# Down projection of a two-layer decoder step: three of four groups in chunk pairs, seven products of halves on 12 or 14 K slots

**Profile.** The page is one execution under the profiler, slowest core; times in us unless marked ns, Lnnn a source line. Parts: engine busy times, 40 slices in busy tenths (PEclk is TensorE's granted clock), DMA queues, the critical chain, the costliest instruction groups (busy, mean ns, idle before and its releaser), DMA issues.

```text
span 2978.7 us, 53068 instructions; the slowest of 8 cores (2967.9 to 2978.7 us)
## 1 busy us (share of the span) xinstructions
PE 2895.2 (97%) x20174; PEld 1889.2 (63%) x20174; DVE 1759.3 (59%) x1957; ACT 907.7 (30%) x1478; POOL 266.1 (9%) x506
## 2 busy tenths in 40 slices
PE   5999999899999999999989999999999999999998
PEld 2555555577755677765545555556776557777655
DVE  4886435888821488862258653378886117888313
ACT  4212123254400255532222212233543004454103
POOL 0000000011000111100000000001110001111000
PEclk8999999999999999999999999999999999999999
DMA  8754796466668766658775348744554775554763
GB/s 212 117 87 71 140 200 121 61 76 78 108 137 180 122 79 77 79 106 176 160 142 119 66 87 192 168 80 64 84 81 101 184 166 87 79 85 73 177 134 129
DMA packets 132645, 348.89 MB, mean 117 GB/s; under 512 B 18500, under 2 KB 36284, under 8 KB 131004
## 3 DMA queue, kind: packets, MB, share of 16 engines
q0 software_dynamic: 73056, 191.14, 46.8%
q1 hardware_dynamic: 49872, 145.68, 15.2%
q10 hardware_dynamic: 9468, 8.68, 1.1%
HBM read 461.07 MB, written 64.94 MB: 177 GB/s over the span
## 4 chain that ended last, share of the span: by engine, by line
PE 87%; DVE 5%; issue 4%; DMA 2%; ACT 1%; SPq 1%; DVEq 0%; ACTq 0%
PE ps L711 36%; PE ps L768 22%; PE ps L626 17%; PE ps L834 9%; PE ps L687 1%; DVE sb_ar L1163 1%; PE ps L870 1%; DMA sb_mix<-xT 1%; DVE sb_big L1196 1%; DVE sb_ar L1451 1%; DMA sb_ar<-st_cconv 1%; SPq L445 1%; PE ps L863 1%; DVE sb_big L1201 0%; DVE sb_mix L1258 0%
## 5 line engine op out<-in xcount | busy, mean ns | idle before, releaser
L711 PE MATMUL ps<-sb_big,sb_ws 128*128 128x293 bf16 x4992 | 674.7, 289 | 0.0
L1163 DVE SCALAR_TENSOR_TENSOR sb_ar<-sb_ar,sb_vecs 128x1040 f32<-128x1040 f32 (+1 forms) x752 | 570.9, 822 | 31.1 <-ACT sb_ar L969 16.4
L711 PEld LDWEIGHTS ps<-sb_big,sb_ws 128*128 128x128 bf16 x4992 | 489.1, 98 | 148.4
L626 PE MATMUL ps<-sb_big,sb_wr 128*128 128x390 bf16 (+6 forms) x3168 | 545.4, 331 | 5.3 <-DVE sb_hR L1173 1.8
L711 PE MATMUL ps<-sb_big,sb_wr 128*128 128x293 bf16 x3744 | 518.1, 290 | 13.3 <-DVE sb_big L1201 13.3
L768 PE MATMUL ps<-sb_mix,sb_wr 128*128 128x390 bf16 x3072 | 523.7, 328 | 2.2 <-DVE sb_ar L1236 2.0
L626 PEld LDWEIGHTS ps<-sb_big,sb_wr 128*128 128x128 bf16 x3168 | 302.9, 98 | 231.3 <-issue 13.6
L711 PEld LDWEIGHTS ps<-sb_big,sb_wr 128*128 128x128 bf16 x3744 | 367.7, 98 | 126.1 <-issue 14.0
L768 PEld LDWEIGHTS ps<-sb_mix,sb_wr 128*128 128x128 bf16 x3072 | 299.1, 97 | 215.9 <-issue 3.7
L975 ACT ACTIVATE sb_ar<-ps 128x586 f32<-128x586 f32 x234 | 154.3, 660 | 690.6 <-PE ps L711 600.4
L1173 DVE TENSOR_TENSOR sb_hR<-ps,sb_hR 128x1170 f32<-128x1170 f32 x48 | 66.1, 1377 | 409.8 <-PE ps L768 406.6
(11 more groups left out here) (112 smaller groups left out, 1901.4 us busy)
## 6 DMA issues: line engine op xcount, KB each, us to landing
sb_wr<-w_up POOLq DMA_DIRECT2D x312, 256.0 KB, 6.3
sb_wr<-w_in POOLq DMA_DIRECT2D x68, 512.0 KB, 6.6
sb_wr<-w_down POOLq DMA_DIRECT2D x48, 704.0 KB, 9.3
sb_hR<-xres SPq DMA_DIRECT2D x48, 585.0 KB, 8.4
xres<-sb_hR SPq DMA_DIRECT2D x48, 585.0 KB, 10.0
xres<-sb_big SPq DMA_DIRECT2D x32, 585.0 KB, 10.7
sb_big<-xres SPq DMA_DIRECT2D x30, 585.0 KB, 15.7
sb_wr<-w_out POOLq DMA_DIRECT2D x32, 512.0 KB, 10.4
```

What stands on the lines that cost most here:

```text
L626: ins = pe.matmul(ps[:, p0:p0 + n], lhsT=wr[:, half * 8 + k, :], rhs=src[:, k, c0:c0 + n], start=(k == 0), stop=(k == 15))
L711: ins = pe.matmul(ps[:, p0:p0 + HC // 2], lhsT=lhsT[:, k, :], rhs=rhs[:, k, c0:c0 + HC // 2], start=start and k == 0, stop=k == 7, skip_gr ...
L1163: v.scalar_tensor_tensor(out=d, in0=ext[:, at[t]:at[t] + dn], scalar=V((wname, t), ci), in1=d, op0=MUL, op1=ADD).then_inc(*dve_done.hit("c ...
```

**Timings so far.**

- runs before, us: median 2982.2 (2981.09 to 3481.39)
- profiled execution, us; its span: 2980.28; 2978.7
- busy, us: PE 2895.2 (97%), DVE 1759.3, ACT 907.7
- chain that ended last: PE 87%, DVE 5%, issue 4%, DMA 2%
- chain, line of the down projection (L768): 22% of the span
- weight queue q0, share of 16 DMA engines: 46.8%, 191.14 MB
- x and other traffic, q1: 15.2%, 145.68 MB
- a w_down load, issue to landing: 704 KB, 9.3 us
- x load; x store in the down stage: 585 KB, 8.4 us; 10.0 us

**Computes.**

```python
# per layer; two layers, then a final RMSNorm
h2 = rmsnorm(x, norm2_g)
up = jnp.einsum('btd,df->btf', h2, w_up.astype(h2.dtype))            # (B, T, 2*D_FF)
up_c, new_ffn = causal_dwconv(st_ffn, up, ffn_conv_w)
act = jax.nn.silu(up_c[..., :D_FF]) * up_c[..., D_FF:]
x = x + jnp.einsum('btf,fd->btd', act, w_down.astype(act.dtype))     # D_FF = 5632, D_MODEL = 2048
```

**Modification.** For the groups (layer 0, part 0), (layer 0, part 1) and (layer 1, part 0) chunks 0 and 1 stay as they were; chunks 2 to 15 go in pairs. Of a pair's 22 K slots, 12 (14 in the second group) are split in two K halves, the two chunks and two column halves of 585, and take seven products of 6 (7) slots by 293 and 292 columns; the other 10 (8) slots are added plainly to the four quarters (R11, R12, R21, R22) in the same column blocks. Weight sums S1 to S4 are made on VectorE for each pair, activation sums T1 to T4 once per group. The ring is allotted in 80 single slots with 16 semaphores, and a pair's weights come in four loads of 6 (7) slots and two of 10 (8).

```diff
-NHALF = 10
+HD, H0 = 585, 293
+NSLICE = 80
+NWSEM = 16
+SEVEN = [[12, 14], [12, 0]]
...
-            for dc in range(16):
+            ks = SEVEN[l][part]
+            for dc in range(2 if ks else 16):
                 loads.append((("D", l, part, dc), w_cols(w_down_d, l, f0 * 128, nf, dc * 128), nf, None))
+            for dc in range(2 if ks else 16, 16, 2):
+                for side, kh, freed in ((0, 0, "dP6"), (1, 0, "dP7"), (1, 1, "dP4"), (0, 1, "dP3")):
+                    loads.append((("V", l, part, dc, side, kh), w_cols(w_down_d, l, (f0 + kh * ks // 2) * 128, ks // 2, (dc + side) * 128), ks // 2,
+                                  (freed, l, part, dc)))
+                for side, freed in ((1, "dR21"), (0, "dR12")):
+                    loads.append((("V", l, part, dc, side, 2), w_cols(w_down_d, l, (f0 + ks) * 128, nf - ks, (dc + side) * 128), nf - ks,
+                                  (freed, l, part, dc)))
...
+        def x_pairs(phase, norm):
+            for dc in range(0, 16, 2):
+                x_store(phase, dc)
+                x_store(phase, dc + 1)
+                if dc + 4 < 16:
+                    for k in (dc, dc + 1):
+                        sp.wait_ge(*x_out[k].last())
+                        if norm is not None:
+                            sp.wait_ge(*act_done.at("h", norm, k))
+                        x_load(phase, k + 4)
...
+        def down_product(name, l, part, dc, ps, lhsT, rhs, start):
+            for k in range(len(rhs)):
+                for dst, c0, n in halves_of(ps):
+                    ins = pe.matmul(dst, lhsT=lhsT[:, k, :], rhs=rhs[k][:, c0:c0 + n], start=start and k == 0, stop=k == len(rhs) - 1,
+                                    skip_group_check=not start)
+            ins.then_inc(*pe_done.hit(name, l, part, dc))
...
+        # down_first: dP1
+        # down_middle: dP7, dR22, dP6, dP2, dR11, dP5 (each behind its sums, copies and loads)
+        # down_late: dP3, dR12, dP4, dR21
...
-                for dc in range(1, 16):
-                    down(l, part, dc)
+                if SEVEN[l][part]:
+                    down(l, part, 1)
+                    down_first(l, part, 2)
+                    down_middle(l, part, 2)
+                    for dc in range(4, 16, 2):
+                        down_first(l, part, dc)
+                        down_late(l, part, dc - 2)
+                        down_middle(l, part, dc)
+                    down_late(l, part, 14)
...
+        # ScalarE: three copies of 585 columns out of PSUM for each pair (after dP1, dP6, dP5)
...
+        def down_sums(l, part, dc):
...
+            v.tensor_tensor(out=S[0], in0=w21, in1=w22, op=ADD).then_inc(*dve_done.hit("dS1", l, part, dc))
+            v.tensor_tensor(out=S[2], in0=w11, in1=w21, op=SUB).then_inc(*dve_done.hit("dS3", l, part, dc))
...
+            v.tensor_tensor(out=S[1], in0=S[0], in1=w11, op=SUB).then_inc(*dve_done.hit("dS2", l, part, dc))
...
+            v.tensor_tensor(out=S[3], in0=w12, in1=S[1], op=SUB).then_inc(*dve_done.hit("dS4", l, part, dc))
...
+        # activation_sums, steps 0 to 3: T3 = B22 - B12, T2 = T3 + B11, T4 = B21 - T2, then B12 = B12 - B11 in place
+        # pair_add: four additions out of PSUM in two column blocks, three more in SBUF, down_sums of the next pair between them
...
                 norm = 2 * l + 2 if part and l < LAST else None
+                if SEVEN[l][part]:
+                    down_sums(l, part, 2)
+                    activation_sums(l, part, 0)
+                    x_add(("D", l, part), 0, norm)
+                    activation_sums(l, part, 1)
+                    activation_sums(l, part, 2)
+                    x_add(("D", l, part), 1, norm)
+                    activation_sums(l, part, 3)
+                    for dc in range(2, 16, 2):
+                        pair_add(l, part, dc, norm)
+                    continue
```

More of the change, by code:

```diff
@@ L118, in weight_ring @@
     place, holder, p = {}, {}, 0
[L119 to L126, removed]
+    for n, (key, nk, freed) in enumerate(uses):
+        if p % NSLICE + nk > NSLICE:
+            p += NSLICE - p % NSLICE
+        slices = [(p + j) % NSLICE for j in range(nk)]
+        p += nk
+        place[key] = (slices[0], list(dict.fromkeys(holder[h] for h in slices if h in holder)), n % NWSEM)
+        for h in slices:
             holder[h] = freed
@@ L184, in _emit @@
     mixF = mixR[:].bitcast(F32)
-    wr = sb("wr", [128, NHALF * 8, 128], BF16)
+    wr = sb("wr", [128, NSLICE, 128], BF16)
     vecs = sb("vecs", [128, NV], F32)
@@ L217, in _emit @@
     fin_n = E[2].bitcast(BF16)
+    arB = ar[:].bitcast(BF16)
     s1, u2 = E[2][:, 0:HC], E[2][:, HC:2 * HC]
@@ L222, in _emit @@
     vv = hRF[:, 7 * W:7 * W + HC]
+    sD, uD, vD = R0[:, 0:HD], R0[:, 600:600 + HD], hRF[:, 7 * W:7 * W + HD]
     ps_all = es.enter_context(nc.psum_tensor("ps", [128, 4096], F32))
@@ L244, in _emit @@
     x_out = [sig(f"x_stored{k}", 16) for k in range(16)]
-    w_in = [sig(f"weights_landed{k}", 16) for k in range(NHALF)]
+    w_in = [sig(f"weights_landed{k}", 16) for k in range(NWSEM)]
     pw_in = sig("pool_weights_landed", 16)
@@ L386, in _emit, with vq, act_quarter, act_sum @@
             f0, nf = DOWNS[l][part]
-            for dc in range(16):
+            ks = SEVEN[l][part]
+            for dc in range(2 if ks else 16):
                 loads.append((("D", l, part, dc), w_cols(w_down_d, l, f0 * 128, nf, dc * 128), nf, None))
+            for dc in range(2 if ks else 16, 16, 2):
[5 more added lines that the diff above has]
+                                  (freed, l, part, dc)))
     place = weight_ring([(key, nk, freed or key) for key, _, nk, freed in loads])
     def wq(l, f, side, kh):
-        half = place[("W", l, f, side, kh)][0]
-        return wr[:, half * 8:half * 8 + 8, :]
+        first = place[("W", l, f, side, kh)][0]
+        return wr[:, first:first + 8, :]
     def flat(w):
         return w.rearrange("p a b -> p (a b)")
+    def vq(l, part, dc, side, kh):
+        first = place[("V", l, part, dc, side, kh)][0]
+        n = SEVEN[l][part] // 2 if kh < 2 else DOWNS[l][part][1] - SEVEN[l][part]
+        return wr[:, first:first + n, :]
+    def act_quarter(l, part, kh, half):
+        n = SEVEN[l][part] // 2
+        return mixR[:, kh * n * W:(kh + 1) * n * W].rearrange("p (a b) -> p a b", b=W)[:, :, half * HD:half * HD + HD]
+    def act_sum(l, part, j):
+        n = SEVEN[l][part] // 2
+        room = arB if part == 0 else big[:, 16 * T:]
+        return room[:, j * n * (HD + 1):(j + 1) * n * (HD + 1)].rearrange("p (a b) -> p a b", b=HD + 1)[:, :, 0:HD]
+    def act_rest(l, part, half):
+        f0, nf = DOWNS[l][part]
+        return [act_slot(f)[:, half * HD:half * HD + HD] for f in range(f0 + SEVEN[l][part], f0 + nf)]
+    def halves_of(ps):
+        return ((ps[:, 0:H0], 0, H0), (ps[:, 512:512 + HD - H0], H0, HD - H0))
+    def dpairs(dc):
+        return (0, 1, 2, 3) if dc // 2 % 2 else (3, 2, 1, 0)
     def strassen(part):
@@ L525, in _ @@
                 x_load(("D", l, 0), dc)
-            x_stream(("D", l, 0), None)
+            x_pairs(("D", l, 0), None)
             for sg in range(5, 11):
@@ L533, in _ @@
                     x_load(("D", l, 1), dc)
-                x_stream(("D", l, 1), 2 * l + 2)
+                x_pairs(("D", l, 1), 2 * l + 2)
             else:
@@ L559, in _ @@
                 pool.wait_ge(*pe_done.at("Q", l - 1, 0))
-            half, before = place[key]
+            first, before, s = place[key]
             for ended in before:
                 pool.wait_ge(*pe_done.at(*ended))
-            pool.dma_start(out=wr[:, half * 8:half * 8 + nk, :].rearrange("p a b -> p (a b)"), in_=src).then_inc(*w_in[half].hit(*key))
+            pool.dma_start(out=wr[:, first:first + nk, :].rearrange("p a b -> p (a b)"), in_=src).then_inc(*w_in[s].hit(*key))
             if kind == "A" and i == 1:
@@ L612, in side_tile, with landed @@
             return tile_of[user]
+        def landed(*key):
+            pe.wait_ge(*w_in[place[key][2]].at(*key))
+            return place[key][0]
         def proj(key, lo, gates=None, middle=None):
-            half, _ = place[key]
-            pe.wait_ge(*w_in[half].at(*key))
+            first = landed(*key)
             ps = tile(key, (dve_done, ("ev",) + key))
@@ L625, in proj @@
                 for p0, c0, n in blocks:
-                    ins = pe.matmul(ps[:, p0:p0 + n], lhsT=wr[:, half * 8 + k, :], rhs=src[:, k, c0:c0 + n], start=(k == 0), stop=(k == 15))
+                    ins = pe.matmul(ps[:, p0:p0 + n], lhsT=wr[:, first + k, :], rhs=src[:, k, c0:c0 + n], start=(k == 0), stop=(k == 15))
             ins.then_inc(*pe_done.hit(*key))
@@ L636, in first_projections @@
                 pe.wait_ge(*(dve_done if k % 2 else act_done).at("h", 0, k))
-                for kind, (half, ps, blocks) in zip("GA", tiles):
+                for kind, (first, ps, blocks) in zip("GA", tiles):
                     if k == 0:
```

(192 more changed lines are left out.)

**Forecast.** TensorE was taken to bound the down stage. From 2982 us, about 27 us less TensorE time and about 10 us of added waits gave 2965 us, range 2947 to 2988, with 0.95 for within 2%.

**Effect.** Run time went down by 0.9%.

| | before | after |
|---|---|---|
| undisturbed runs, us | 2980.93 to 2982.2 | 2953.92 and 2954.27 |
| ratio | | 0.991, 95% interval 0.9894 to 0.9926 |
| profiled execution, us; its span | 2980.28; 2978.7 | 2953.92; 2952.4 |
| down groups from chunk 2 on, first and third, us (one core) | 154.19 each | 145.83 each |
| the same of the second group, with the wait behind it | 156.15 | 145.67 |

A forecast was written before the change was run, and what follows sets the result against it.

The forecast's parts named there:

- 27 us of TensorE's time: Down-stage pairs: 22.02 us falls to 20.8 (12 slots) or 20.6 (14); 1.2 us for 14 pairs, 1.4 for 7.
- 10 us of waits: Down groups: TensorE waits 2 to 4 us at each group's start and 1 us at its end, about 10 in all.
- few us more: Down stage: smaller weight loads cost a few us more.
- What bounds the stage: Down stage: TensorE bounds it, busy for all of a 100 us window at full clock; VectorE works 12 us, ScalarE none.
- The waits at the start of a group: Chunk 1's addition, freeing R22's bank, stands behind three activation sums of 2.4 us or more; 2 to 4 us waiting per group.
- The waits at the end of a group: End of each down group: 1 us of waiting.
- the strongest way to slower: Down pairs: smaller loads fill DMA some 20 of 20.8 us, stopping TensorE 2 to 3 us a pair: about 3005 us; 0.04.

**Why the prediction was right, and where it was wrong.**

The prediction said faster, 2965 us, in a range of 2947 to 2988, with a chance of 0.95 for within 2%; measured were 2954 us, 0.9% less than before. Direction and range held. Its sum was 2982 less 27 us of TensorE's time plus 10 us of waits. The first term came out 2.7 us too small and the second 7 us too large, both to the same side; the "few us more" that it named for smaller loads are not in its 2965, and did not show.

What bounds the stage. It was said that TensorE alone bounds the down projection, busy for a whole 100 us window at the full clock. The cause of the gain is just that: TensorE issues 164 (or 162) matmuls of 293 columns for a pair of chunks in place of 132 of 390, 20.67 us in place of 22.02. The kernel that had the new pairs, loads and ring but multiplied all quarters plainly (176 matmuls) took 22.13 us a pair and ended 0.09% (-0.01% to 0.19%) above the kernel before. With the new ring alone the ratio was 1.0002. With one of the seven products left out a pair took 19.16 us, 1.51 less, and the three groups together 30 us less. So the time followed the matmuls, and nothing else in the change brought any that shows.

The size of that term. It was put at 27 us from rates of the old trace, 127.3 ns rounded to 127 for 293 columns. The trace after has 126.0 ns; 14 pairs x 1.35 us and 7 x 1.54 us are 29.7 us (a pair of the second group takes 20.48 us: its 145.67 us less 0.96 and 1.37 us of waits, by 7). The smaller gap per matmul is why: 126.0 ns is 4.1 ns over 292.5 columns at 2.4 GHz, the 127.3 ns of the up projection is 5.2 over its 293, and 166.9 ns is 4.4 over 390. Why the up projection pays a nanosecond more is open. Part of the saving is spent on more, shorter matmuls: a pair has 3510 columns less, 1.46 us at 2.4 GHz, and 1.35 us of it arrived, as the gap is paid 32 times more. The Trainium skill (TensorE: Matmul & The Clock Gate, "Back-to-back issue gap") gives N / 2.4 + 2.5 ns for an isolated warm matmul; an estimate by it is 21.8 - 20.4 = 1.4 us a pair, close to the trace's 1.35, though the trace's fixed part is larger, 4.1 to 4.4 ns. For a stream of weight loads and matmuls the same section has less, about 131 ns at N = 512; this trace, with a weight load ahead of every matmul, has 166.9 ns at 390 columns, and the measurement decides.

The waits at the start of a group: this step failed, and it failed in the overlap. Two to four us of waiting per group were taken, because the addition of chunk 1, which frees a bank that the first pair needs (for R22), stands behind three activation sums that were put at 2.4 us, and more on odd rows. TensorE did not wait there at all: all three sums were over before chunk 1 left TensorE, VectorE then waited 2.08 us for it, and the addition ended 1.3 us before R22 began (848.41 and 849.73 us). By these times sums of 2.4 us each, 1.2 us more in all, would still have hidden. They took 2.0 us each, as the prediction scaled a weight sum in proportion: such sums took 0.55 us for 768 elements and 0.685 for 1024, which is 0.5 ns an element and some 0.16 us a sum whatever its size, and makes an estimate of 1.95 us for 3510. Rows that begin at column 585, 1170 bytes into a row, cost nothing: the sum whose operands both begin there took the same 2.00 us as the one whose rows all begin at multiples of 4 bytes, 1.75 elements a ns, twice the 0.85 of the float32 addition of a chunk (1170 in 1.38 us). The Trainium skill (VectorE: DVE Perf Modes, "Mode 2×_1P") asks for operands aligned to 4 bytes where two 16-bit results come in each cycle; by that rule these rows would run at half the rate, and the measured 2.00 us, which decides, says that they did not.

The waits at the end of a group: said to be 1 us, and they are 0.96 us in each of the three, for ScalarE's copy of what the fifth product (P5) left, which the third (P3) needs and which no product of a next pair covers. The sum is then 29.7 - 2.9 = 26.8 us, with 0.4 us less wait ahead of layer 1 the 27.2 us by which the three groups became shorter; "about 10 us in all" should have been 3.

The loads: the strongest way to slower was that smaller loads cost more per byte, so that the DMA engines are filled for some 20 of 20.8 us and TensorE stops. The amount was right, 0.97 of 20.67 us, or 20.0, as a mean of the eight cores; what was drawn from it failed. TensorE waited for no load and no x tile in the pairs, not even on the core whose share was 1.01. The reason given holds only in part, so the match is partly luck: the same loads with all quarters multiplied plainly filled 18.7 us a pair (0.845 of 22.13) against 17.7 before (0.805 of 22.02), and what made up the other 1.3 us of the rise is not shown. With one product fewer the share read 0.99 to 1.03, and the only wait of TensorE for DMA in the pairs, on one core of eight, was 0.4 us. Only with half of the slots computed did loads and x tiles stop the stage, at 18.0 us a pair with the granted clock at 0.89. What lets TensorE run on may be the room that the ring (80 slots for 44 of a pair) and four x tiles give; that was not tried by itself.

**What to carry to other kernels.**

Where a stage keeps TensorE busy without a gap, price a Strassen cut by counting its matmuls with the start-to-start time that the trace shows for that width; here seven products in place of eight on 12 or 14 of 22 slots gave 6 to 7% of a pair and 0.9% of the kernel. Before a sum on another engine is booked as a wait, follow when its result is needed: here VectorE's busy share went from 12 to 41% in the stage and cost nothing, as each sum had a product between it and its user, and the loss of 0.96 us a group stood where the pipeline of pairs ends. A DMA share near 1 was no floor here: to find how far the next limit is, compute fewer slots with the same traffic, and read the period at which the stage stops getting shorter together with the granted clock, since matmuls at a lower clock can lengthen that period.

**What was not expected of the hardware.**

In the kernel with one product fewer, TensorE's granted clock dropped in three stretches of the second group though the engine had no idle time just before or in them; the first of them, with the windows before and after it:

```profile
core 2: us, PE busy (x) PEld busy (x) DVE busy (x) ACT busy (x) POOL busy (x), PEclk, DMA share, GB/s
1358.00:1364.00 6.00, 6.00 (x50) 4.61 (x49) 3.10 (x5) 4.72 (x5) 1.86 (x4) 1.00 1.12 181
1364.60:1368.80 4.20, 4.20 (x30) 3.05 (x29) 2.43 (x5) 0.72 (x2) 0.00 (x0) 0.81 1.12 205
1370.00:1380.00 10.00, 10.00 (x81) 7.69 (x80) 5.86 (x10) 1.23 (x2) 2.65 (x5) 1.00 1.01 206
```

At 0.81, 14 matmuls took 2.11 us in place of 1.77; the six such blocks cost 2 us of the 33.5 that the product left out was expected to give. The clock reads 0.81 in each microsecond of the stretch. Cores 2 and 3 show it at the same times, and the other six read 1.00 throughout (1320 to 1440 us). What set it off is open.

The same kernel, and the one with half of the slots, read DMA shares of 1.03 over 100 us and more, so packet times overlap or hold waiting; which of the two was not told apart. The time to landing does not follow the share: on one core a load of 192 KB landed in 7.3 us at a share of 0.94 in the changed kernel and in 11.0 at 1.03 with one product fewer, but in 11.3 at 0.87 with all quarters multiplied plainly. With half of the slots it took 15.7 (another core, 1.06).
